# A hybrid decoder block on eight cores: attention outputs transposed on TensorE, residual rows added on GpSimd

**Trace summary.** One profiled execution on the slowest core, in us unless ns is written; L12 is line 12 of the kernel. 1 busy time (PEld: TensorE's weight loads), 2 busy tenths in 40 slices (PEclk: granted clock), 3 DMA queues, 4 the chain that ended last, 5 costly groups with the idle time before them and its releaser, 6 DMA issues.

```text
span 2894.5 us, 57402 instructions; the slowest of 8 cores (2861.0 to 2894.5 us)
## 1 busy us (share of the span) xinstructions
PE 2651.7 (92%) x18866; PEld 1510.0 (52%) x19104; DVE 1520.9 (53%) x3002; ACT 1407.8 (49%) x2846; POOL 190.6 (7%) x230
## 2 busy tenths in 40 slices
PE   3799999888899999999989999998989998999998
PEld 2366666666544444444445666666664444444444
DVE  4677677777433833233237777777773355112212
ACT  5366577677622854145124656677773245112111
POOL 0000000100010011001000000000001100110100
PEclk8699899999999999999988988999989999999999
DMA  6110221502242698456420211113034336863632
GB/s 144 25 23 21 24 24 20 46 13 38 53 44 23 213 178 134 107 107 112 90 56 3 39 24 24 24 13 38 10 42 70 39 105 186 115 103 106 82 46 95
DMA packets 262787, 192.41 MB, mean 66 GB/s; under 512 B 141610, under 2 KB 232236, under 8 KB 262508
## 3 DMA queue, kind: packets, MB, share of 16 engines
q0 software_dynamic: 199712, 87.05, 25.2%
q1 hardware_dynamic: 62796, 101.69, 11.9%
HBM read 233.52 MB, written 33.55 MB: 92 GB/s over the span
## 4 chain that ended last, share of the span: by engine, by line
PE 74%; DVE 10%; issue 7%; ACT 4%; DMA 4%; DVEq 0%; SPq 0%; ACTq 0%; POOL 0%; POOLq 0%
PE ps L730 20%; PE ps L743 10%; PE ps L650 8%; PE ps L677 8%; PE ps L612 7%; PE ps L563 6%; PE ps L587 5%; DVE pmax L1011 5%; PE ps L692 4%; PE ps L619 3%; DMA xin<-x 2%; ACT junk L753 1%; DVE tst L880 1%; PE ps L566 1%; PE ps L653 1%
## 5 line engine op out<-in xcount | busy, mean ns | idle before, releaser
L1011 DVE TENSOR_REDUCE pmax<-ps 128x1 f32<-128x512 f32 (+3 forms) x1280 | 753.0, 607 | 278.1 <-PE ps L650 172.7
L796 ACT ACTIVATE pbf<-ps 128x512 bf16<-128x512 f32 (+1 forms) x1152 | 641.0, 572 | 378.1 <-PE ps L563 231.5
L730 PE MATMUL ps<-reg,wgu 128*128 128x512 bf16 x2756 | 612.1, 381 | 3.4 <-DMA wgu<-w_up 0.3
L650 PE MATMUL ps<-qk,qk 80*128 80x512 bf16 (+3 forms) x1280 | 463.8, 367 | 62.7 <-DVE pmax L1011 35.1
L563 PE MATMUL ps<-qk,qk 82*128 82x256 bf16 (+1 forms) x2304 | 464.2, 277 | 4.1 <-DMA qk<-mrow 3.6
L730 PEld LDWEIGHTS ps<-reg,wgu 128*128 128x128 bf16 x2816 | 275.2, 98 | 329.9 <-issue 5.8
L587 PE MATMUL ps<-vv,pbf 128*128 128x65 bf16 (+1 forms) x4352 | 394.0, 212 | 21.1 <-ACT pbf L796 12.5
L587 PEld LDWEIGHTS ps<-vv,pbf 128*128 128x128 bf16 x4352 | 312.4, 100 | 66.0 <-issue 34.9
L1071 DVE TENSOR_TENSOR actT<-ps,sg 128x512 bf16<-128x512 f32 x176 | 121.7, 691 | 404.9 <-PE ps L730 390.8
L612 PE MATMUL ps<-reg,wsl 128*128 128x512 bf16 x920 | 284.3, 393 | 34.0 <-DVE pmax L1011 14.9
L743 PE MATMUL ps<-Wd,actT 128*128 128x512 bf16 x1380 | 303.1, 379 | 6.2 <-DVE actT L1071 4.7
(11 more groups left out here) (99 smaller groups left out, 2355.0 us busy)
## 6 DMA issues: line engine op xcount, KB each, us to landing
xin<-x SPq DMA_DIRECT2D x64, 512.0 KB, 4.3
wgu<-w_gate POOLq DMA_DIRECT2D x44, 512.0 KB, 7.9
wgu<-w_up POOLq DMA_DIRECT2D x44, 512.0 KB, 9.9
x1s<-tst SPq DMA_DIRECT2D x32, 512.0 KB, 3.1
xin<-x1s SPq DMA_DIRECT2D x32, 512.0 KB, 3.8
y<-tst SPq DMA_DIRECT2D x32, 512.0 KB, 2.9
wsl<-w_in POOLq DMA_DIRECT2D x48, 256.0 KB, 6.9
Wd<-w_down POOLq DMA_DIRECT2D x22, 512.0 KB, 12.9
```

The source lines that it names most:

```text
L650: ins = e.matmul(ps[:, bank, 0:k1 - 512 * pc], lhsT=q[0:80, b * 128:(b + 1) * 128], rhs=kx[0:80, 512 * pc:k1], start=True, stop=not diagonal)
L730: ins = e.matmul(ps[:, b0 + up, :], lhsT=wg[:, kc, w0:w0 + 128], rhs=h2T[:, kc, cs], start=(kc == 0), stop=(kc == 7))
L796: e.activation(out=PBF[us % NPB][:, 0:w], in_=ps[:, us % 3, 0:w], func=AF.Exp).then_inc(s_exp, 1)
L1011: e.tensor_reduce(out=pmax[a][:, b, pc:pc + 1], in_=ps[:, bank, 0:nk], axis=AX.X, op=ALU.max).then_inc(s_edve, 1)
```

**Old kernel.**

- time, median of 3 runs: 2897.2 us (2889.44 to 3046.5)
- the profiled execution's own time: 2896.03 us
- its span, slowest core: 2894.5 us (cores from 2861.0)
- TensorE busy: 2651.7 us, 92%
- VectorE busy: 1520.9 us, 53%
- ScalarE busy: 1407.8 us, 49%
- GpSimd busy: 190.6 us, 7% (issues of DMAs)
- chain that ended last: TensorE 74%, VectorE 10%, issue 7%, ScalarE 4%, DMA 4%

**Reference program.**

```python
for l in range(DEPTH):                                    # DEPTH = 1; x is (16, 2048, 1024) float32
    h = rms_norm(x, norm_mix_pre_g[l])
    mq, mk, mv, dq, dk, dv, ga, gb = jnp.split(h @ w_in[l], split_at, axis=-1)
    ya = moba_attention(heads(mq), heads(mk), heads(mv), moba_slopes)      # 8 block-sparse heads of 64
    yb = diff_attention(dq1, dq2, dk1, dk2, heads(dv), lam, diff_slopes)   # 4 differential heads of 128
    yb = rms_norm(yb, diff_subln_g[l], SUBLN_EPS) * (1.0 - lam_init)
    merged = (jax.nn.sigmoid(ga) * (ya @ w_branch_a[l])
              + jax.nn.sigmoid(gb) * (yb @ w_branch_b[l]))
    x = x + rms_norm(merged @ w_out[l], norm_mix_post_g[l])                # the output projection
    h = rms_norm(x, norm_ffn_pre_g[l])
    f = (jax.nn.silu(h @ w_gate[l]) * (h @ w_up[l])) @ w_down[l]
    x = x + rms_norm(f, norm_ffn_post_g[l])
```

**Patch.** The DMA transposes are taken out. A new kind of pass, `yt`, transposes four 128x128 tiles of YG on TensorE into one of the filler banks, and ScalarE copies the bank to REG. There are four such passes to a group; the last of the last group is made in the merge, in a bank of the merge. In the output projection VectorE still multiplies by scale and gain, and GpSimd adds the residual row in place. Waits follow the new owners.

```diff
+        lag = 3.3 if g < 4 else 6.3
+        plan += [(36 + (b + 1) * (2 * b + 3) + lag, ("yt", g, b, 0, 0)) for b in range(3)]
+        if g >= 1:
+            plan += [((3.3 if g <= 4 else 6.3), ("yt", g - 1, 3, 0, 0))]
...
+        def y_transposes(seq, g, b, bank):
+            psb = ps[:, bank, :].bitcast(BF16)
+            if g < 4:
+                e.wait_ge(s_fin, 128 * seq + 16 * g + 8 + 2 * b + 2)
+            else:
+                e.wait_ge(s_dy, 32 * seq + 8 * (g - 4) + 2 * b + 2)
+            for t in range(4):
+                ins = e.transpose(out=psb[:, t * 128:(t + 1) * 128], in_=YG[g % 2][:, 4 * b + t, :], identity=ident[:])
+            return ins
...
+                    elif pk == "yt":
+                        ins = y_transposes(seq, g, a, bank)
...
                     if step == 1:
-                        e.wait_ge(s_yt, 256 * (seq + 1))
                         e.wait_ge(s_fin, 128 * (seq + 1))
+                        y_transposes(seq, 7, 3, MBANK[1][0]).then_inc(s_yt, 1)
+                    if step == 2:
+                        e.wait_ge(s_ytc, seq + 1)
...
+        def y_copy(seq, g, b, bank):
+            return e.activation(out=REG[1 - seq % 2][:, g, b * 512:(b + 1) * 512],
+                                in_=ps[:, bank, :].bitcast(BF16)[:, 0:512], func=AF.Copy)
...
         def out_rows_scale(seq, k):
             kk = 16 * seq + k
-            e.wait_ge(s_ot, 3 * kk + 3)
+            e.wait_ge(s_oa, kk + 1)
             row_scale(e, TST[k % 2][:], kk, SSH, s_frs)
...
-                rows_out(e, pair(k), SSO[kk % 4], GA, rows_loaded(e, "o", seq, k)[:], kk, s_ot)
+                for hf in range(2):
+                    e.scalar_tensor_tensor(out=TST[k % 2][:, hf * 512:(hf + 1) * 512], in0=ps[:, pair(k) + hf, :],
+                                           scalar=SSO[kk % 4][:, 1:2], in1=GA[:, hf * 512:(hf + 1) * 512],
+                                           op0=ALU.mult, op1=ALU.mult).then_inc(s_ot, 1)
...
+            for k in range(16):
+                kk = 16 * seq + k
+                x_k = rows_loaded(e, "o", seq, k)
+                e.wait_ge(s_ot, 2 * kk + 2)
+                e.tensor_tensor(out=TST[k % 2][:], in0=TST[k % 2][:], in1=x_k[:], op=ALU.add).then_inc(s_oa, 1)
             e.wait_ge(s_op, 16 * (seq + 1))
...
-        def y_rows(seq, g, hf):
...
-            e.dma_start_transpose(out=REG[1 - seq % 2][:, g, hf * 1024:(hf + 1) * 1024].rearrange("p (t n) -> p t n", n=128),
-                                  in_=YG[g % 2][:, 8 * hf:8 * hf + 8, :].rearrange("p t d -> p (t d)")
-                                  ).then_inc(s_yt, 16)
```

More of the change, by code:

```diff
@@ L114 @@
     CHUNK_END[_u.ch] = _i + 1
-PASS_PARTS = {"q": 4, "k": 4, "v": 8, "ks": 1, "gi": 1, "gm": 1, "gr": 1, "mt": 1}
+PASS_PARTS = {"q": 4, "k": 4, "v": 8, "ks": 1, "gi": 1, "gm": 1, "gr": 1, "mt": 1, "yt": 1}
 EMPTIED_BY_DVE = ("ks", "gi", "gm", "gr")
@@ L438, in build @@
     s_dy = sem("diff_outputs")
-    s_yt = sem("y_transposed")
+    s_yt = sem("last_y_transposed")
+    s_ytc = sem("last_y_copied")
     s_wm = [sem("merge_weights_%d" % i) for i in range(2)]
@@ L448, in build @@
     s_ot = sem("out_scaled")
+    s_oa = sem("out_residual_added")
     s_os = [sem("x1_stored_%d" % i) for i in range(2)]
@@ L480, in rows_used @@
         else:
-            e.wait_ge(s_ot if what == "o" else s_pt, 3 * n)
+            e.wait_ge(s_oa if what == "o" else s_pt, n if what == "o" else 3 * n)
     def stored(e, sems, seq, k):
@@ L493, in pair_read @@
         if n < 16:
-            e.wait_ge(s_ot, 3 * (16 * seq + n) + 2)
+            e.wait_ge(s_ot, 2 * (16 * seq + n) + 2)
             return
@@ L831, in program_act @@
                                      func=AF.Copy).then_inc(s_eact, 1)
+                    elif pk == "yt":
+                        y_copy(seq, g, a, bank).then_inc(s_eact, 1)
                     else:
@@ L843, in program_act @@
                 e.activation(out=SB_[i % 2][:], in_=ps[:, banks[3], :], func=AF.Sigmoid).then_inc(s_sg, 1)
+                if step == 0:
+                    e.wait_ge(s_yt, seq + 1)
+                    y_copy(seq, 7, 3, MBANK[1][0]).then_inc(s_ytc, 1)
             for k in range(16):
@@ L958, in program_dve @@
                     e.wait_ge(s_pv, seq * NU + CHUNK_END[ch])
-                    if ch % 16 == 0 and 8 * seq + g >= 2:
-                        e.wait_ge(s_yt, 32 * (8 * seq + g - 1))
+                    if ch % 16 == 0 and g >= 2:
+                        made(e, seq, ("yt", g - 2, 3, 0, 0))
                     e.reciprocal(out=r[:], in_=acc[:, :, lc]).then_inc(s_rl, 1)
@@ L1200, in program_sp @@
                 if g >= 1:
-                    y_rows(seq, g - 1, 1)
                     if g < 7:
@@ L1210, in program_sp @@
                 max_rows(seq, g, 1, 1)
-                y_rows(seq, g, 0)
                 if g < 7:
                     max_rows(seq, g + 1, 0, 0)
-            y_rows(seq, 7, 1)
             for k in range(17):
@@ L1218, in program_sp @@
                 if k >= 1:
-                    e.wait_ge(s_ot, 3 * (16 * seq + k))
+                    e.wait_ge(s_oa, 16 * seq + k)
                     e.dma_start(out=x1s[seq, (k - 1) * 128:k * 128, :],
@@ L1224, in program_sp @@
             if seq + 1 < nseq:
-                e.wait_ge(s_ot, 48 * (seq + 1))
+                e.wait_ge(s_ot, 32 * (seq + 1))
                 e.dma_start(out=GA[:], in_=g_pre.partition_broadcast(128)).then_inc(s_ga, 16)
```

**Effect.** Slower: a run takes 1.8% more time than it did.

The change makes the kernel slower: the ratio to the time before is 1.018, with a 95% interval of 1.0125 to 1.0234. It is taken from the runs in which no die's cores showed a lower granted clock than the others: 2943.98, 2945.24 and 2956.65 us, against 2889.44, 2897.2 and 2903.24 us before. The forecast was 2908 us within 2884 to 2928 us.

A forecast was written before the change was run, and what follows sets the result against it. The prediction took TensorE to set the pace in attention and ScalarE in the output projection. Its terms, +15 + 4 - 7 = +12 us, gave 2908 us, between 2884 and 2928 us.

The forecast's parts named there:

- 15 us for the transposes: Attention: 256 added TensorE transposes, 23.3 us by the input rows' transposes, less about a third falling into row-maxima waits: +15 us.
- 4 us for their copies: Attention: 64 ScalarE copies, 38 us in all, into time of which a third is free; some exponentials delayed: +4 us.
- 7 us back in the output projection: Output projection: the stage follows ScalarE, the fuller engine; part of TensorE's wait for normalised rows returns: -7 us.
- the transposing DMAs cost nothing on the path: Attention: none of TensorE's larger waits is for the transposing DMAs, so removing them gives back almost nothing.
- VectorE's relief gains nothing: Output projection: VectorE loses 1.225 us a row tile, but ScalarE keeps all its work and sets the stage's pace.
- The 17.8 us: Output projection: TensorE's wait for normalised rows before the change, of which the forecast took 7 us as returning.
- a slow add in the chain: Output projection: GpSimd's unpriced add lies between scaled row and second scale; if slow, it would lose the 7 us again.

**Why the prediction was wrong.**

**The outcome and its cause.** The forecast was 12 us slower: 15 us for the transposes and 4 us for their copies, less 7 us back in the output projection. The kernel became 1.8% slower, about 52 us, by two causes that add up. With the transposes alone it took 1.0113 of the time before, with the GpSimd add alone 1.0074. The larger loss, 33 of the 54 us of span, is TensorE's new work and its new waits in attention. The rest is the residual add: 12.5 us in the output projections, where GpSimd's add and VectorE's normalisation exclude each other, and 8 us in the first halves of the FFN, where weights and last rows come later.

**That the transposing DMAs cost nothing on the path: right.** No large wait of TensorE ended with them before, and with the transposes in their place no stage became more than 2 us shorter. No run took them out alone.

**That the transposes cost 15 us, a third of them hidden in waits for row maxima: the first term that was mis-sized.** They take 0.61 us for eight, 19.5 us for 256, and none of it was hidden: from each sequence's first finished chunk to the merge, mean over the cores, TensorE's wait for row maxima went from 49.0 to 51.8 us with the transposes alone, and its idle time as a whole rose from 124.9 to 138.7 us. The waits were counted as room. They belong to passes in a fixed order over three PSUM banks, and a pass more made its own.

**That the copies cost 4 us: mis-sized as well.** The 14 us of idle time stand against these 4 us, and 10.3 of the 14 are waits for a bank that ScalarE had yet to empty of attention outputs. The share of ScalarE's time that was free said nothing about them, because TensorE waits for the moment at which ScalarE, in its own order, comes to that copy. With copies of 220 in place of 593 ns, 8.2 of the 10.3 us stayed and attention still lost 22 us, in a run that spent less time at the lower clock. Own work (19.5) and idle time (13.8) together make 33.3 us, against 35.0 measured; the clock was not the same in the two runs, so this agrees within a few us, not exactly.

**That the output projection follows ScalarE and gives back 7 us: the step that failed.** The two projections became 12.5 us longer: TensorE's idle time in them rose from 9.0 to 20.9 us (mean over the cores). That VectorE's relief gains nothing was half seen: with the exclusion out of the way the projections took 133.9 us against 134.9 us, so at most 1 us of the 7 came back, in a kernel that holds the PSUM banks a little longer. The 17.8 us from which the 7 were taken were also one core's; the mean was 9.7 us. What was missed is the loss. The forecast feared a slow add in the chain, but length was not the cause. GpSimd takes 2.35 us for the add, VectorE took 1.225 us; that alone costs nothing here. But the add is released just before VectorE normalises the row ahead, both read two SBUF operands, and the second to start is held up until the first is nearly through: normalisations of up to 3.2 us in place of 1.28, adds of up to 3.35 us in place of 2.35. With only the add on GpSimd the projections took 147.3 us; when the normalisation then took its second factor from PSUM in place of SBUF, no operation was stretched, the add stayed at 2.35 us, TensorE's idle time in the projections fell from 21.6 to 8.2 us and the projections to 133.9 us.

The Trainium skill, in "SBUF — State Buffer", section "Who interferes with whom", says that a VectorE instruction with two SBUF inputs contends with a GpSimd instruction that reads SBUF; it calls such contention an exclusive lock, in which the order of issue decides who blocks. These runs agree: a normalisation that began 0.23 us behind the add ended 1.08 us after it. In "GPSIMD Engine Reference", section "3.1 Elementwise — side-by-side cycle accounting", it puts a GpSimd add at 1.96 times VectorE's, for rows of 2048; at 1024 these runs have 2352 ns (median) against 1225 ns, 1.92 times.

**What no step of the forecast named: GpSimd's queue.** It issues the FFN's weight loads too, and here they stood behind its last adds. In the profiled cores the first down weights went out 6.9 us after the first gate product in place of 1.6 us ahead of it, and TensorE's waits for gate and up weights grew from 0.4 to 5.3 us (mean over the cores). With two down-weight loads moved ahead of the last add they were 1.4 us, and 3.9 of the 7.9 us came back. The other 4 us there lie in TensorE's waits as well: 2.8 us for the last row tiles, which come later, and 1.1 us for weights.

**What stays open.** Why the first set of transposes is not absorbed while an equal second set in the same pass mostly is: 1.55 against 0.61 us in one stretch at full clock. The first set also comes with a new table of banks, which the second leaves as it is: as the kernels compute it, 454 of the 804 older passes of a sequence stand in another bank than before, 28 passes take their bank after one of the new passes, and 41 after another older pass than before. That this costs part of the loss would fit, but no run kept the table and added the passes, or changed the table alone.

**What to carry to other kernels.**

Idle time of an engine that walks a fixed list over a few shared buffers should not be counted as room for a new pass: price the pass with its full own time and with a wait for whoever empties its buffer. Before work is moved from VectorE to GpSimd, look at what VectorE does at the moment the moved work is released: if it reads two SBUF operands while GpSimd reads SBUF, the two can run one after the other as here, and the relief becomes a stall. And count what else hangs in the queue of the engine that takes the work on, loads above all.

**What the runs showed of the hardware.**

- GpSimd's 128x1024 float32 add takes 2.35 us, and beside a VectorE operation with one SBUF and one PSUM input neither is stretched (2338 to 2365 ns in 32 adds, 1270 to 1282 ns in 30 normalisations). With two SBUF inputs they exclude each other, in either order (normalisations of up to 3.2 us, adds of up to 3.35 us).
- A 128x128 bf16 transpose on TensorE takes 76 ns in a run of eight (0.61 us), though the mean of a single one is listed as 228 ns; the listed means overlap.
- The time that TensorE loses to the lower clock in attention, counted in us at 1.2 GHz as a mean over the cores, moved between 133 and 176 us from kernel to kernel, and was 156 against 169 us in two whose attention is the same. That is enough to hide or feign an effect of some us, so attention had to be compared in stretches that ran at full clock.
